# Four down-projection loads of the first expert layer, ordered behind the first row gather

### What does this kernel compute?

```
def hier_moe(h, w_group, b_group, w_router, b_router, w_gate, w_up, w_down):
    ...
    gates = (jax.nn.one_hot(eidx, N_EXPERTS, dtype=f32) * p_e[..., None]).sum(1).astype(x.dtype)
    for grp in range(N_GROUPS):
        ...
        act = jax.nn.silu(hg) * hu * gates[:, sl, None]
        y = y + jnp.einsum('tef,efd->td', act, w_down[sl])
...
    for l in range(DEPTH):
        if l < N_A_LAYERS:
            h = h + mlstm_mixer(rmsnorm(h, norm_mix[l]), m_w_in[l], m_b_gate[l], m_g_out[l], m_w_out[l])
        else:
            ...
            h = h + fox_mixer(rmsnorm(h, norm_mix[l]), f_w_q[j], f_q_norm[j], f_w_o[j], k_sh, v_sh, F_sh)
        h = h + hier_moe(rmsnorm(h, norm_ffn[l]), moe_w_group[l], moe_b_group[l], moe_w_router[l],
                         moe_b_router[l], moe_w_gate[l], moe_w_up[l], moe_w_down[l])
```

### Which lines change?

The wait of SyncE for the landing of the first gather stands ahead of the four down units of rounds 0 and 1 instead of behind them. It is in layer 0 alone; the order of the loads stays, and nothing else changes.

```
                 gate_up(0)
                 gate_up(1)
+                if l == 0:
+                    sp.wait_ge(sem("x_in0"), 16)
                 down(0)
                 down(1)
-                if l == 0:
-                    sp.wait_ge(sem("x_in0"), 16)
                 gate_up(2, (0,))
                 down(2)
                 gate_up(2, (1,))
```

### Where does the old version spend its time?

One profiled execution on the slowest core, in us unless ns is written; L12 is line 12 of the kernel. 1 busy time (PEld: TensorE's weight loads), 2 busy tenths in 40 slices (PEclk: granted clock), 3 DMA queues, 4 the chain that ended last, 5 costly groups with the idle time before them and its releaser, 6 DMA issues.

```text
span 589.2 us, 9201 instructions
## 1 busy us (share of the span) xinstructions
PE 567.5 (96%) x3669; PEld 367.7 (62%) x3669; DVE 213.4 (36%) x622; ACT 147.2 (25%) x409; POOL 41.1 (7%) x90
## 2 busy tenths in 40 slices
PE   8999999999869999999999999999999999999996
PEld 4787878889753454444367777787799634333332
DVE  3553114331205574444364433444422246122223
ACT  3313113331213121111064233333312322111110
POOL 8000000000000120000002101111000011000000
PEclk9999999999969999999999999999999999999999
DMA  9979630030749799999999705030303989999991
GB/s 285 349 181 349 233 130 1 5 138 1 260 183 384 290 422 421 417 421 421 365 348 356 243 6 209 2 143 0 107 37 102 386 343 384 420 421 421 419 388 73
DMA packets 58647, 148.25 MB, mean 252 GB/s; under 512 B 10060, under 2 KB 42892, under 8 KB 46316
## 3 DMA queue, kind: packets, MB, share of 16 engines
q1 hardware_dynamic: 54112, 136.06, 61.9%
q0 software_dynamic: 2848, 10.36, 4.7%
q10 hardware_dynamic: 1644, 1.24, 0.8%
HBM read 144.41 MB, written 3.23 MB: 251 GB/s over the span
## 4 chain that ended last, share of the span: by engine, by line
PE 85%; DMA 10%; DVE 3%; ACT 1%; issue 1%; SPq 0%; DVEq 0%; ACTq 0%
PE bank L1563 29%; PE bank L1894 17%; PE bank L1705 9%; PE bank L1921 7%; DMA ring<-in_moe_w_up 7%; PE bank L1947 3%; PE bank L1865 2%; DMA qk_area<-xs,idx 2%; PE bank L1674 2%; PE bank L2102 1%; PE bank L2087 1%; PE bank L1950 1%; PE bank L2133 1%; PE bank L1849 1%; DMA xs<-big 1%; PE bank L1579 1%
## 5 line engine op out<-in xcount | busy, mean ns | idle before, releaser
L1563 PE MATMUL bank<-hxT,ring 128*128 128x272 f32 x576 | 138.2, 394 | 1.2 <-ACT hxT L896 0.8
L1563 PEld LDWEIGHTS bank<-hxT,ring 128*128 128x128 f32 x576 | 108.0, 190 | 23.4 <-issue 2.6
L1894 PE MATMUL bank<-ring,gate_area 128*64 128x512 f32 (+1 forms) x608 | 114.9, 596 | 1.8 <-DMA ring<-in_moe_w_up 1.7
L1894 PEld LDWEIGHTS bank<-ring,gate_area 128*64 128x64 f32 (+1 forms) x608 | 35.3, 125 | 57.4 <-issue 56.1
L1705 PE MATMUL bank<-tok,ring 128*128 128x128 f32 (+1 forms) x512 | 64.7, 284 | 0.1
L1705 PEld LDWEIGHTS bank<-tok,ring 128*128 128x128 f32 x512 | 61.8, 196 | 1.7 <-issue 1.5
L1921 PE MATMUL bank<-ring,gate_area 128*32 128x512 f32 x448 | 51.7, 595 | 0.0
L1242 DVE TENSOR_TENSOR qk_area<-qk_area,bank 128x256 f32<-128x256 f32 x16 | 6.7, 421 | 81.9 <-ACT qk_area L841 81.9
L1921 PEld LDWEIGHTS bank<-ring,gate_area 128*32 128x32 f32 x448 | 13.9, 110 | 32.7 <-issue 31.8
L841 ACT ACTIVATE qk_area<-bank 128x256 f32<-128x256 f32 x16 | 6.1, 383 | 101.2 <-PE bank L1894 101.2
L833 ACT ACTIVATE gate_area<-bank,gains_x 128x128 f32<-128x128 f32 x64 | 18.2, 367 | 49.7 <-PE bank L1865 44.5
(11 more groups left out here) (314 smaller groups left out, 646.3 us busy)
## 6 DMA issues: line engine op xcount, KB each, us to landing
ring<-in_moe_w_gate SPq DMA_DIRECT2D x30, 1024.0 KB, 13.3
ring<-in_moe_w_up SPq DMA_DIRECT2D x30, 1024.0 KB, 15.5
ring<-in_moe_w_down SPq DMA_DIRECT2D x28, 1024.0 KB, 18.6
ring<-in_m_w_in SPq DMA_DIRECT2D x11, 1024.0 KB, 12.7
ring<-in_kv_w SPq DMA_DIRECT2D x8, 1024.0 KB, 13.2
ring<-in_m_w_out SPq DMA_DIRECT2D x4, 1024.0 KB, 12.4
ring<-in_f_w_q SPq DMA_DIRECT2D x4, 1024.0 KB, 12.6
ring<-in_f_w_o SPq DMA_DIRECT2D x4, 1024.0 KB, 7.0
```

The costliest lines, as they stand in the source:

```text
L1563: ins = pe.matmul(bank[c % 2][:, 0:n], w[:, k, half * P:half * P + P], x[:, k, 0:n], start=(k == 0), stop=(k == KB - 1))
L1894: ins = pe.matmul(bank[1][s, :], xgT[b % 2][:, q, s], unit_gate_up(g, q), start=(q == 0), stop=(q == KB - 1))
```

### How long did it take before?

| | before |
|---|---|
| time, median of 3 executions | 589.73 us (588.26 to 592.15) |
| profiled execution: its own time, its span | 591.12 us, 589.2 us |
| TensorE busy | 567.5 us (96%) |
| chain that ended last: TensorE, DMA | 85%, 10% |
| of that chain: `DMA ring<-in_moe_w_up`, `DMA qk_area<-xs,idx` | 7%, 2% |
| DMA, mean over the span; a slice full of weight loads | 252 GB/s; 421 GB/s |
| the gather of round 0: issued, landed behind its issue | 157.70 us, 9.1 us |
| loads issued from 148 to 168 us | gate x1, up x1, down x3 |

### Did it help?

The edit saved 1.1% of the run time.

With the change the kernel took 583.75 us, the median of four executions (582.26 to 585.44), against 589.47 us for the kernel before, the median of four (588.26 to 592.15). The ratio is 0.9892, with a 95% interval of 0.9872 to 0.9912: 5.7 us faster.

The account below looks back on a forecast made before the run. The prediction took TensorE to bound the kernel around the change, standing still 7.73 us for the first gather. From 589.7 us it took 4.4 us for the wait and 0.2 for the clock: 585.1 us, range 582.6 to 588.6.

Parts of the forecast that it names:

- The gather alone would land after 4.5 us: First gather, issued at 157.70 us: without the 3 MB of down units it lands 4.5 us after issue, instead of 9.2.
- The wait would shrink by 4.4 us, to 3.3 us: TensorE's 7.73 us wait for the first gather shrinks by 4.4 us, the gather landing at about 162.5 us.
- Three down units stood in the gather's way: Three of the four down units, issued from 155.75 us on, share the DMA engines with the gather: some 3 MB.
- With a wait of 3.3 us the clock most likely still falls; 0.2 us counted: TensorE's clock around the first gather still drops to half speed; 0.2 us counted back, at best 2.3.
- The held loads find room: Three down units start near 162.5 us and take 7.5 us; all four are there some 5 us before the first down.
- The way to slower: Displaced loads push the last down unit, a write and later gathers past 190 us; TensorE waits there, 592 us.
- The sum: Whole kernel: 589.7 us less 4.4 for the wait and 0.2 for the clock gives 585.1 us.
- faster by over 1%: Whole kernel's time falls by more than 1%; chance 0.2.
- within 1%: Whole kernel's time stays within 1% of that before; chance 0.76.

### Why was the prediction right, with one term mis-sized and one premise wrong?

The kernel came out faster, by 5.7 us (583.75 us, ratio 0.9892, interval 0.9872 to 0.9912); 585.1 us had been forecast, with a range of 582.6 to 588.6. The main cause is the DMA engines: two down units (1 MB each of the experts' down-projection weights), needed only some 38 us later, were in flight ahead of the 0.5 MB gather of expert rows for which TensorE stood waiting. With all the down units held back the gather landed 4.3 us after its issue instead of 9.1 us, and the wait shrank from 7.73 to 2.54 us. With those two units put back alone, the gather landed after 8.4 us and the kernel took 590.40 us beside 590.52 us before: the whole gain was gone. The wait's 5.2 us in the profiles come near the 5.7 us by themselves; what the clock added in ordinary executions stays open, as told below.

Point by point:

- **The gather alone would land after 4.5 us.** Right: 4.3 us. This was read from a later gather of the same kernel, issued while the DMA engines stood idle; weight loads followed 1.8 us behind it. How the early loads held the first gather up shows packet by packet: before, it moved none until 162 us, 4.3 us behind its issue, while the weights' queue moved 0.40 to 0.45 MB in each microsecond; then, until 166 us, both moved side by side, 28 to 44 packets of the gather and 33 to 51 of the weights in each. By the Trainium skill, page "DMA: Bandwidth & Descriptors", section "Queues, rings and completion order", a DMA engine takes turns between the queues that have work for it, a whole packet at a time. The trace agrees from 162 us on, where the packets of the two are near in number; in the kernel after, the first packets came within 2.5 us of the gather's issue, so turns of single packets do not account for the 4.3 us without one. What held the gather there, beyond the two loads ahead of it, is not shown.
- **The wait would shrink by 4.4 us, to 3.3 us.** It shrank by 5.2 us, to 2.5 us, 0.8 us more than forecast. The forecast put the landing at 162.5 us, though issue at 157.70 us and 4.5 us make 162.2: 0.3 us of the miss. In the profile the gather took 4.8 us less than before, and it was issued 0.35 us earlier, counted from a vector addition ahead of it. At least a part of that is luck: from that addition to the issue it was 1.96 and 2.20 us in two profiles of the changed kernel, and 2.1 to 2.3 us in three with the loads in the old order.
- **Three down units stood in the gather's way.** Wrong in part. A row that merged four issues under one start was read as three issues at that time; asked in narrow stretches, the trace shows two ahead of the gather and the third at 158.95 us, just behind it. The loads landed in the order of their issue, and the gather ended with the second, ahead of the third. The size of the wait did not hang on it, since it came from the gather's landing and not from a sum of megabytes. What the third does is less plain: held alone, it gained nothing; set free alone, it cost 2 to 4 us of the gain in the median (ratios of 0.9963 and 0.9953 where all held gave 0.9892 and 0.9915), though in two profiled executions the gather landed after 4.4 and 4.9 us. So the two units ahead undo the whole gain when they are put back, but holding them alone secures only a third to a half of it.
- **With a wait of 3.3 us the clock most likely still falls; 0.2 us counted.** In the profile this is the term that was mis-sized. There the wait was 2.5 us and the clock stayed at 2.4 GHz, which gave back 2.20 us: TensorE's work between two vector additions, one on either side of the gather, took 9.45 us instead of 11.65. The mean clock of the executions lay between 0.988 and 0.994 before and between 0.993 and 0.999 after. Whether a wait of 3.3 us would have lost the clock was not seen: it stayed up after 2.86 us and fell after 3.59 us. The size varies too, as in another execution with 7.64 us of wait the half clock cost 1.4 us and not 2.2. In the medians 0.2 us is not excluded, as told below. The Trainium skill, page "TensorE: Matmul & The Clock Gate", Part 1, says that the gate passes the full or half the clock by how busy the engine has lately been; the traces agree, with 0.50 and 1.00 the only levels that last in the stretches read around the gather.
- **The held loads find room.** Right. They land about 12 us ahead of the first down (5 had been forecast), and from the vector addition behind the gather to the end the two kernels took 414.4 and 414.5 us. The way to slower, a jam of loads at 190 us, did not happen.
- **The sum**, 4.4 + 0.2 = 4.6 us, is 1.1 us short of the 5.7 us between the medians. The measured 1.1% lies on the side of "faster by over 1%", which had been given 0.2, but on the 1% line the result is undecided: the interval of the ratio reaches from 1.3% faster to 0.9% faster, where "within 1%" had been given 0.76.

What stays open is the split in ordinary executions. The profiled pair has 5.2 us from the wait and 2.2 us from the clock, 7.4 us in all, more than the medians' 5.7; the profiled execution of before took 591.12 us, above its median, and that of after 582.96 us, below it. Filling the wait of the kernel before with 6.8 us of work that nothing needs kept the clock up and shortened the profiled stretch by 2.45 us, but the median by 0.9 us only, with an interval that includes no change at all. Filling 2.2 us of the 2.5 us that are left in the changed kernel changed nothing that can be measured (0.9918 against 0.9915). From the interval of the first of these (1.9 us faster to 0.3 us slower), and if the filling costs nothing itself, I estimate that the clock's share of the median gain is somewhere from nothing to 1.9 us.

### What carries over to other kernels?

When a small transfer gates the critical engine, look at what the other queues issued in the microseconds ahead of its issue, and hold back whatever is not needed soon: 2 MB of weights issued ahead of the gather brought 5 us of wait here, and holding them back cost nothing that could be measured, as the DMA engines had run dry a few microseconds later. Take the price of the transfer alone from another instance of it in the same trace that was issued to idle engines. Do not count a fixed price for each megabyte: loads ahead of the small transfer and loads behind it did not cost the same. And read issue times one by one before you count what stands in the way, since merged rows hide them. Where a trace gives packets by queue, it shows when a transfer began to move, and not only when it was issued and landed.

### What did the runs show of the hardware?

- The delay of the gather is not proportional to the load around it: 4.3 to 4.5 us with one 1 MB load issued about 2 us ahead of it, 4.4 and 4.9 us with another 1 MB just behind it as well, 8.4 us with two more ahead, 9.0 to 9.3 us with two more ahead and one behind.
- A small transfer of one queue can stand still while another queue runs: in the kernel before the gather moved no packet for 4.3 us behind its issue (157.70 to 162 us), with the weights' queue at 0.40 to 0.45 MB in each full microsecond of it, and then moved about one packet for each of the weights'.
- The clock can fall after the wait is over, and the price varies. With a wait of 3.59 us it was still full when TensorE resumed at 162.01 us and fell at 163 us, so that all of the half-speed time was work: 1.6 us lost. In the kernel before, with 7.73 us of wait, it fell between 161 and 162 us, while TensorE still stood, and rose between 171 and 172 us: 2.2 us lost. With 7.64 us of wait, in the kernel with two units put back, 1.4 us were lost. Waits of 2.54, 2.77 and 2.86 us left it up in the profiled executions.
- A float32 matmul of 128x128 by 128 columns shows as two instructions and takes 0.226 us at the full clock (60 of them: 13.56 us).
